# Latent attention heads in staggered order, sparse weight slots freed earlier, and a rotation that reads from PSUM

### What is the reference?

```python
def mla_mixer(h, ...):                       # layers 0 and 3: 8 heads, 128 + 64 (rotary) wide
    q = concat([q_nope, apply_rope(q_pe, cos, sin)])
    k = concat([k_nope, broadcast(apply_rope(k_pe, cos, sin))])
    return blocked_causal_softmax(q, k, v, (128 + 64) ** -0.5) @ w_out   # query blocks of 128

def second_block(x, ...):
    z = rms_norm_2(x, norm1_g) @ w_in
    q_n, kc, vc, ksl, vsl, kwn, vwn, g_nsa, dil, mg = split(z)
    # heads of 64: normed, and their first 16 features rotated
    # kc, vc: blocks of 32 tokens compressed to 31 by gelu(flat @ w1) @ w2
    y_nsa = nsa_attention(...)               # compressed, selected and window branch, gated by g_nsa
    y_dil = dilated_attention(dil, ...)      # dilations 1, 4, 16
    gm = sigmoid(mg)
    x = x + (gm[0] * (y_nsa @ w_up_nsa) + gm[1] * (y_dil @ w_up_dil)) @ w_o
    return x + peer(rms_norm_2(x, norm2_g), ...)   # expert keys: q [8 heads, 2 halves of 64] x 128 keys
```

### What was edited?

Latent attention: the rows of a head take the query blocks in the order 2, 0, 3, 1, and a head's last two rows stand between the first two rows of the next head. Where two rows that follow one another at an even place belong to different heads, TensorE issues both 128-row products first and then both 64-row products. VectorE's low half of a finished head comes at the start of its step.

Sparse stage: a slot is loaded again when GpSimd has made its lower half, and no longer when TensorE has used it (but for the slot that TensorE reads directly); ScalarE makes halves one slot further ahead. Cosine and sine are copied to PSUM banks 4 and 5, the spread inverse norms go to banks 6 and 7, and each operation of the rotation has one operand in PSUM; the spreads stand singly or in pairs in more places. The gates' slot (24 of 128 columns are now computed) comes ahead of the second token tile, and the norm of the compressed keys within that tile. A table of ScalarE is loaded ahead. The last six merge gates begin one step earlier in the dilated rows.

Experts: the key scores of the two halves alternate.

```diff
 ARENA = 52
+MLA_ORDER = (2, 0, 3, 1)
 MIXERS = ("mla", "sb", "ret", "mla")
 STAGES = tuple(s for i in range(LAYERS) for s in ((MIXERS[i], i), ("ffn", i))) + (("nsa", 4), ("peer", 4))
...
 MERGE_LATE = 16 - MERGE_EARLY
+COMPRESS_OUT = 20 + 4 + 4 * 4 + 1
 MERGE_BANK = 7
...
         def mla_rows():
             rows = []
-            for hd in range(MLA_H):
-                half = slice(64 * (hd % 2), 64 * (hd % 2) + 64)
-                for qb in range(TB):
-                    q = slice(qb * P, qb * P + P)
-                    n = (qb + 1) * P
-                    products = [(arena[:, hd, q], arena[:, 12 + hd, 0:n]),
-                                (arena[half, 8 + hd // 2, q], arena[half, 28, 0:n])]
-                    values = [(P, arena[:, 20 + 2 * kb:22 + 2 * kb, :]
-                               .rearrange("p a t -> p (a t)")[:, hd * P:hd * P + P]) for kb in range(qb + 1)]
-                    mask = const("mla", "causal")[:, (TB - 1 - qb) * P:T]
-                    rows.append(Row([Seg(products, n, mask, values)], None, None, hd, qb, True, True,
-                                    arena16[:, hd] if qb == TB - 1 else None, 0, P))
+            for step in range(MLA_H + 1):
+                for place in range(2):
+                    for hd, at in ((step - 1, place + 2), (step, place)):
+                        if not 0 <= hd < MLA_H:
+                            continue
+                        half = slice(64 * (hd % 2), 64 * (hd % 2) + 64)
+                        qb = MLA_ORDER[at]
+                        q = slice(qb * P, qb * P + P)
+                        n = (qb + 1) * P
+                        products = [(arena[:, hd, q], arena[:, 12 + hd, 0:n]),
+                                    (arena[half, 8 + hd // 2, q], arena[half, 28, 0:n])]
+                        values = [(P, arena[:, 20 + 2 * kb:22 + 2 * kb, :]
+                                   .rearrange("p a t -> p (a t)")[:, hd * P:hd * P + P]) for kb in range(qb + 1)]
+                        mask = const("mla", "causal")[:, (TB - 1 - qb) * P:T]
+                        rows.append(Row([Seg(products, n, mask, values)], None, None, hd, qb, True, True,
+                                        arena16[:, hd] if at == TB - 1 else None, 0, P))
             return rows
         def nsa_pairs():
...
                 end = at + slots_of((kind, layer))
-                freed = s_used if n == 0 or kind == "nsa" else s_wlow
+                freed = s_used if n == 0 else s_wlow
                 if kind == "ffn" and layer < last_layer:
...
                         late(c)
+                if kind == "nsa":
+                    again = end - slots_of((kind, layer)) + COMPRESS_OUT + RING
+                    stream(at, again, freed)
+                    one(again, s_used)
+                    at = again + 1
                 stream(at, end, freed)
                 at = end
...
                 for i in range(len(rows) + lag + 2):
-                    if i < len(rows):
-                        for sg in rows[i].segs:
+                    alone = i % 2 or rows[min(i + 1, len(rows) - 1)].group == rows[min(i, len(rows) - 1)].group
+                    if i < len(rows) and not (i % 2 and rows[i].group != rows[i - 1].group):
+                        beside = [rows[i]] if alone else [rows[i], rows[i + 1]]
+                        for n, r in enumerate(beside):
+                            g = seen["seg"] + n
+                            if g - base_seg >= 3:
+                                pe.wait_ge(s_masked, seen["mask"] + g - base_seg - 2)
+                            (a, b), keys = r.segs[0].products[0], r.segs[0].keys
+                            nc.tensor.matmul(ps[:, g % 3, 0:keys], a, b, start=True, stop=False)
+                        for r in beside:
                             g = seen["seg"]
-                            if g - base_seg >= 3:
-                                pe.wait_ge(s_masked, seen["mask"] + g - base_seg - 2)
-                            for k, (a, b) in enumerate(sg.products):
-                                mm = nc.tensor.matmul(ps[:, g % 3, 0:sg.keys], a, b, start=(k == 0),
-                                                      stop=(k == len(sg.products) - 1))
-                            mm.then_inc(s_score, 1)
+                            (a, b), keys = r.segs[0].products[1], r.segs[0].keys
+                            nc.tensor.matmul(ps[:, g % 3, 0:keys], a, b, start=False, stop=True).then_inc(s_score, 1)
                             seen["seg"] += 1
...
                         gi = group_of.index(r.group)
-                        if r.qb == 0 and r.start and gi >= 2:
+                        if r.qb == MLA_ORDER[0] and gi >= 2:
                             pe.wait_ge(s_o, base_group + gi - 1)
...
                         pe.wait_ge(s_rr, 2)
-                    if units[0] >= 4:
-                        pe.wait_ge(s_rope, units[0] - 2)
+                    if units[-1] >= 2:
+                        pe.wait_ge(s_rope, units[-1] - 1)
                     for u in units:
...
                         own = slice(32 * (u % UNITS % 4), 32 * (u % UNITS % 4) + 32)
-                        nc.tensor.matmul(ps[:, 4 + u % 4, 0:n], spreads[own, lo:lo + P], y[own, 5, 0:n],
+                        nc.tensor.matmul(ps[:, 6 + u % 2, 0:n], spreads[own, lo:lo + P], y[own, 5, 0:n],
                                          start=True, stop=True).then_inc(s_spread, 1)
-                turns = iter(range(0, UNITS, 2))
+                turns = iter(range(UNITS))
                 def some_turns(n):
-                    for _ in range(n):
-                        u = next(turns)
-                        spread((u, u + 1), T)
+                    if n:
+                        spread([next(turns) for _ in range(n)], T)
                 first_tiles()
...
                     else:
-                        some_turns((0, 0, 1, 1)[s])
+                        some_turns((0, 0, 2, 1)[s])
                 token_tiles(after_first)
...
                         linear(inputs, 1)
-                        some_turns(1)
+                        some_turns((1, 1, 2, 1)[2 * kind + m])
                         b = bank()
...
                         compressed = seen["tile"]
+                        some_turns((1, 1, 0, 1)[2 * kind + m])
                         linear(inputs, 1)
+                        some_turns((2, 1, 2, 1)[2 * kind + m])
                 linear(inputs, 1)
+                some_turns(1)
                 w = ring[:, slot(), :]
...
                 linear(inputs, 1)
-                token_tiles(lambda s: some_turns((1, 1, 1, 0)[s]))
-                wait(s_sq, "sq", 1)
-                pe.wait_ge(s_rope, UNITS)
-                nc.tensor.matmul(ps[0:32, 6, 0:N_CMP], window[:, STATS:STATS + 32], y[:, 7, 0:N_CMP],
-                                 start=True, stop=True).then_inc(s_stat, 1)
                 b = bank()
...
                     for k in range(C):
-                        mm = split_tokens(b[:, tb * P:tb * P + P], w, slice(k * P, k * P + P), h16[:, k],
+                        mm = split_tokens(b[:, tb * P:tb * P + 24], w, slice(k * P, k * P + 24), h16[:, k],
                                           slice(tb * P, tb * P + P), k == 0, k == C - 1)
                 mm.then_inc(s_used, 1)
-                spread((UNITS,), N_CMP)
+                def after_second(s):
+                    if s == 1:
+                        wait(s_sq, "sq", 1)
+                        pe.wait_ge(s_rope, UNITS)
+                        nc.tensor.matmul(ps[0:32, 6, 0:N_CMP], window[:, STATS:STATS + 32], y[:, 7, 0:N_CMP],
+                                         start=True, stop=True).then_inc(s_stat, 1)
+                    if s == 2:
+                        spread((UNITS,), N_CMP)
+                token_tiles(after_second)
                 pe.wait_ge(s_evac, seen["tile"])
                 pe.wait_ge(s_rope, UNITS + 1)
                 def merge_half(i, half):
-                    if not 1 <= i <= MERGE_LATE:
+                    if i >= MERGE_LATE:
                         return
...
                         pe.wait_ge(s_evac, t0 + head_tiles(("q", m)))
-                        for c in range(2):
-                            b = bank()
-                            half = slice(64 * c, 64 * c + 64)
-                            for tb in range(TB):
+                        banks = [bank(), bank()]
+                        for tb in range(TB):
+                            for c, b in enumerate(banks):
+                                half = slice(64 * c, 64 * c + 64)
                                 mm = nc.tensor.matmul(b[:, tb * P:tb * P + P], arena[half, m, tb * P:tb * P + P],
                                                       keys[half, :], start=True, stop=True)
-                            mm.then_inc(s_tile, 1)
+                                if tb == TB - 1:
+                                    mm.then_inc(s_tile, 1)
```

(51 more changed lines are left out.)

### Where does the old version spend its time?

One profiled execution on the slowest core, in us unless ns is written; L12 is line 12 of the kernel. 1 busy time (PEld: TensorE's weight loads), 2 busy tenths in 40 slices (PEclk: granted clock), 3 DMA queues, 4 the chain that ended last, 5 costly groups with the idle time before them and its releaser, 6 DMA issues.

```text
span 4308.0 us, 69467 instructions
## 1 busy us (share of the span) xinstructions
PE 4095.3 (95%) x25436; PEld 2282.6 (53%) x25436; DVE 2355.4 (55%) x4761; ACT 2473.3 (57%) x3441; POOL 1978.1 (46%) x1149
## 2 busy tenths in 40 slices
PE   7999999899999999999999999889999999999999
PEld 4554464454464446446554464355455656556555
DVE  6764231674263436535551132663599986685774
ACT  5567445767454546754667455565566555556544
POOL 3145444454443335434144344401355658759667
PEclk9989999999999999999999999999999999999999
DMA  4456322056322224722023322301234557759668
GB/s 189 167 185 235 102 86 79 20 195 230 98 94 81 79 79 156 273 98 84 25 89 102 102 90 93 113 6 35 95 118 161 206 191 273 283 200 324 236 226 294
DMA packets 160504, 623.76 MB, mean 145 GB/s; under 512 B 17824, under 2 KB 17952, under 8 KB 156800
## 3 DMA queue, kind: packets, MB, share of 16 engines
q1 hardware_dynamic: 123120, 483.65, 32.7%
q0 software_dynamic: 37136, 136.74, 8.5%
HBM read 618.22 MB, written 2.10 MB: 144 GB/s over the span
## 4 chain that ended last, share of the span: by engine, by line
PE 40%; issue 28%; POOL 17%; DVE 10%; DMA 4%; ACT 2%; POOLq 0%; ACTq 0%; DVEq 0%; SPq 0%
POOL halves L688 13%; PE ps L985 10%; PE ps L986 10%; PE ps L987 10%; POOL rows L777 3%; DMA rows<-v_rows,h 2%; DVE rows L3307 1%; PE ps L919 1%; PE ps L920 1%; PE ps L921 1%; DMA rows<-u_rows,h 1%; PE ps L1690 1%; PE ps L1046 1%; DVE rows L3306 1%; DVE rows L3441 1%
## 5 line engine op out<-in xcount | busy, mean ns | idle before, releaser
L688 POOL TENSOR_TENSOR halves<-ring,halves 128x1024 f16<-128x1024 f32 x718 | 1577.3, 2200 | 2101.4 <-ACT halves L1807 1869.9
L985 PE MATMUL ps<-h,halves 128*128 128x512 f16 (+1 forms) x2688 | 971.0, 361 | 21.9 <-POOL halves L688 12.0
L986 PE MATMUL ps<-h,halves 128*128 128x512 f16 (+1 forms) x2688 | 970.8, 361 | 0.0
L987 PE MATMUL ps<-h,halves 128*128 128x512 f16 (+1 forms) x2688 | 970.1, 361 | 0.0
L1795 ACT ACTIVATE ring<-ring 128x1024 f32<-128x1024 f32 x718 | 754.1, 1051 | 264.1 <-PE ps L987 133.9
L985 PE MATMUL ps<-rows,halves 128*128 128x512 f16 (+2 forms) x2320 | 811.7, 353 | 58.4 <-POOL halves L688 44.7
L1807 ACT ACTIVATE halves<-ring 128x1024 f16<-128x1024 f32 x718 | 758.9, 1057 | 103.8 <-issue 40.9
L986 PE MATMUL ps<-rows,halves 128*128 128x512 f16 (+2 forms) x2320 | 811.0, 352 | 0.0
L987 PE MATMUL ps<-rows,halves 128*128 128x512 f16 (+2 forms) x2320 | 810.6, 352 | 0.0
L985 PEld LDWEIGHTS ps<-h,halves 128*128 128x128 f16 x2688 | 264.1, 98 | 293.1 <-issue 36.0
L987 PEld LDWEIGHTS ps<-h,halves 128*128 128x128 f16 x2688 | 264.1, 98 | 266.6 <-issue 7.3
(11 more groups left out here) (345 smaller groups left out, 5982.5 us busy)
## 6 DMA issues: line engine op xcount, KB each, us to landing
ring<-wstream SPq DMA_DIRECT2D x718, 512.0 KB, 3.3
rows<-ada SPq DMA_DIRECT2D x96, 768.0 KB, 4.7
rows<-ada_first SPq DMA_DIRECT2D x24, 1024.0 KB, 5.9
x<-x_in POOLq DMA_DIRECT2D x1, 2048.0 KB, 14.1
rows<-u_rows,h POOLq DMA_INDIRECT x128, 5.6
rows<-v_rows,h POOLq DMA_INDIRECT x128, 6.2
out<-x SPq DMA_DIRECT2D x8, 256.0 KB, 2.9
rows<-phase_nsa SPq DMA_DIRECT2D x1, 1600.0 KB, 6.7
```

The lines of the kernel that those rows point to most:

```text
L688: nc.gpsimd.tensor_tensor(halves[:, j % RING, 1, :], ring[:, j % RING, :], halves[:, j % RING, 0, :], ALU.subtract).then_inc(s_wlow, 1)
L985: nc.tensor.matmul(out_, high, act16[:, 0, :], start=first, stop=False)
L986: nc.tensor.matmul(out_, high, act16[:, 1, :], start=False, stop=False)
L987: return nc.tensor.matmul(out_, low, act16[:, 0, :], start=False, stop=last)
```

### How fast was the old version?

| | |
|---|---|
| time, median of 3 runs | 4313.19 us (4310.54 to 4313.63) |
| profiled execution | 4309.82 us |
| its span | 4308.0 us |
| TensorE matmuls (PE) | 4095.3 us busy, 95% |
| TensorE weight loads (PEld) | 2282.6 us, 53% |
| VectorE (DVE) | 2355.4 us, 55% |
| ScalarE (ACT) | 2473.3 us, 57% |
| GpSimd (POOL) | 1978.1 us, 46% |
| mean granted TensorE clock | 0.981 |

### What happened to the run time?

Faster: a run takes 0.62% less time than it did.

| | before | after |
|---|---|---|
| median | 4311.86 us (4308.46 to 4313.63, 4 runs) | 4282.99 us (4280.53 to 4285.70, 4 runs) |
| span of the profiled execution | 4308.0 us | 4278.7 us |
| ratio of the runs | | 0.9938, 95% interval 0.9926 to 0.9951 |

The account below looks back on a forecast made before the run. TensorE, busy for 95% of the span, was taken as the bound. Latent layers 5 + 8, sparse projections 15 and expert keys 2 summed to 30 us; slightly discounted, that gave 4286 us, between 4270 and 4301.

Parts of the forecast that it names:

- the sum of the forecast: Whole kernel: 5 us and 8 us in latent attention, 15 us sparse projections, 2 us expert keys, 30 us together, discounted slightly.
- The sparse term: Sparse projections: 15 us, from TensorE's waits for weight halves and the last rotation and from clock granted back.
- 12 us of waits: Sparse projections: TensorE's waits of 8.2 us for weight halves and 8.2 us for the last rotation shrink by 12 us.
- 3 us of clock: Sparse projections: clock granted back to TensorE, whose mean clock was 0.90, gives 3 us.
- the wait for the last rotation: Sparse projections: 8.2 us, shortened by the second token tile beside the compressed keys and a rotation operand in PSUM.
- The latent term: Latent attention: rotary products hide behind longer ones in 14 pairs; 8 us in layer 3, 5 us in layer 0.
- the loads of modulation weights: Latent attention, layer 0: VectorE already waits 13.6 us for these weights, which may hold the end back; so 5 us.
- The experts' keys: Experts: key scores in alternate halves of the array, 2 us.
- The merge gates: Dilated rows: the gates move fill from the rows' end to their start, 0 us.
- The way to the other side: Latent pairs wait for masks (8 us lost, 8 us not won), GpSimd lengthens the rotation wait by half: 4325 us; slower 0.03.

### Why was the prediction right, with parts that missed in both directions?

The forecast was 4286 us (4270 to 4301); 4283.0 was measured against 4311.9 before, a gain of 28.9 us where the sum of the forecast was 30. The sign, the time, the main place (the sparse projections) and the mechanism there (waits taken away and clock granted back) were right; the sizes of the terms were not, and their errors cancelled. That the sum came so near is luck.

**The main cause.** Of the 28.9 us, 24.0 were won in the sparse projections, between the first spread of an inverse norm and the first attention row (129.9 to 105.9 us), because TensorE hardly stands still there any more and its clock no longer falls. Before, it was idle for 20.3 us: 10.9 in four waits of 2.7 us for GpSimd's weight halves, 8.2 for the last rotation, 1.2 at the start of attention. Now it is idle for 2.2 us. And right behind each of the four waits for halves, and in and behind the wait of 8.2 us, the granted clock of the kernel before was 0.50, the level of 1.2 GHz (PEclk):

```profile
core 0: us, PE busy (x) PEld busy (x) DVE busy (x) ACT busy (x) POOL busy (x), PEclk, DMA share, GB/s
2698.70:2702.00 3.30, 3.30 (x10) 1.21 (x8) 3.23 (x6) 3.22 (x4) 2.31 (x1) 0.50 0.12 48
2715.80:2719.10 3.30, 3.30 (x9) 1.22 (x8) 3.24 (x5) 2.25 (x4) 2.24 (x2) 0.50 0.22 91
2732.80:2736.10 3.30, 3.21 (x8) 1.17 (x9) 3.23 (x6) 2.42 (x4) 2.13 (x1) 0.50 0.40 151
2749.90:2753.20 3.30, 2.89 (x7) 1.04 (x8) 3.23 (x6) 2.82 (x4) 2.45 (x3) 0.50 0.42 165
2797.70:2804.40 6.70, 3.46 (x33) 3.43 (x34) 3.36 (x4) 1.74 (x3) 1.10 (x1) 0.50 0.01 2
```

TensorE was busy for 16.2 us in these rows; at full clock that is half, so the low clock cost about 8 us (an estimate). With the 18.1 us of idle time, about 3 us for the gates' slot (24 of 128 columns; at the pace of its last matmuls before, 0.056 us each at full clock, its 96 would have taken 5.4 us, and they take 2.5) and 5.6 us lost to the spreads, which mostly run singly now (10.1 to 15.7 us), that makes 23.5 of the 24.0 us.

**What the rotation in PSUM is worth.** VectorE rotates 18 head pairs while GpSimd makes the lower halves of the weights. With both operands in SBUF its operations all but stood still while GpSimd worked: the same 128x512 addition took 2.64 us when it began just behind a subtraction of GpSimd and 0.69 us when GpSimd was idle. With cosine, sine and the turned part in PSUM every operation with two inputs has one of them in PSUM, and all of these took 0.68 to 0.70 us, beside GpSimd too. With the operands alone moved back to SBUF, the stretch took 122.4 us and the kernel 4299.9 us, 16.9 more (median; three of its seven runs were only some 12 us above). With GpSimd's subtractions cut to 64 of 1024 columns on top of that, the stretch took 106.0 us with all operands in SBUF. So in the changed kernel the rotation's freedom from GpSimd is worth 16.5 us. It is not shown that it brought 16.5 of the 24.0: those 16.5 us stand in waits that the kernel before did not have. TensorE waited 11.6 us, in three waits, to write a spread, since the spreads share two banks where they had four. Slow operations with four banks were not tried in the changed kernel. The Trainium skill has this rule: by "SBUF — State Buffer", section "Who interferes with whom", a VectorE instruction with two SBUF inputs contends with a GpSimd instruction that reads SBUF, and one with at most one SBUF input, outside VectorE's two-port modes, does not; the traces agree, with 1203 ns on average against 687 ns for the two kinds in one run.

**The sparse term: 15 us forecast, 24.0 measured.** It was the sum of 12 us of waits and 3 us of clock, and both were too small: 18.1 us of idle time and about 8 us of clock were won. I had read the waits for halves from a window that began after one of them, 8.2 in place of 10.9 us, and then discounted the sum; for the 3 us of clock the forecast gives no working. The narrower gates' slot and the single spreads had no term. With the slots loaded late again, three waits of 1.4 us and one of 2.5 us came back, the clock stayed at 1.00, and the stretch took 6.6 us more; before, it was 0.50 behind each wait of 2.7 us. With the rotation in SBUF it was 0.50 at the waits of 6.2 and 4.2 us, and the mean was 0.94. What makes the difference between those waits was not looked for.

**Which part removes the wait for the last rotation.** The forecast gave it to the new order, with the second token tile beside the compressed keys, and named the PSUM operand as a help. The new order is not needed for it: with the order alone put back the projections took 2.1 us more and no wait stood ahead of the norm of the compressed keys. But none stood there with the slow rotation and the new order either. What all these runs keep is the new place of the spreads, which the forecast did not name. Before, VectorE had waited 17.5 us for a spread and then had six pairs left; the last two spreads ran side by side at 2786.3 us, in the second token tile. In the changed kernel the last spread of a pair ran at 2747.5 us, ahead of that tile. The first two rows are of the kernel before, the third of the changed one:

```profile
2774.76 0.01 DVE L3256 LOAD_MASK_SELECT rows<-rows  x1 [17.48 <-PE ps L1499]
2786.28 1.13 PE L1499 MATMUL ps<-rows 32*128 32x512 f32 x4
2747.53 1.12 PE L1517 MATMUL ps<-rows 32*128 32x512 f32 x2
```

The rotation then ended at 2752.2 us, 15 us ahead of the norm. So the earlier spreads are the likeliest cause, but they were not put back in any run. Slow operations had their part in the old wait: the six pairs took 26.0 us where an undisturbed pair took 3.4 us, some 5.5 of the 8.2 us (an estimate from the same trace). The forecast for the run with the rotation in SBUF, that VectorE had slack since it waited 46.3 us for spreads before, failed as well: an average of idle time said nothing of the two moments at which TensorE needed a bank.

The three parts, each taken back alone, cost 6.6 us (slots), 16.5 us (rotation) and 2.1 us (order). That this comes to 25.2 us is no check on the 24.0: the places of the spreads and the narrower slot stayed in all three runs, and the waits were not those of before.

**The latent term: 13 us forecast, 6.7 measured.** The mechanism was right: 64-row products in the two halves of the array run side by side (four passes of 512 and 384 columns in 1.12 us, where 128-row passes of the same widths took 1.67 us), and TensorE's own work shrank by 8.6 us in layer 0 and 9.4 us in layer 3, where 8 was forecast. The Trainium skill, "TensorE: Matmul & The Clock Gate", section "The mechanism" of its part on packing, says that tiles of the array on different rows overlap; the trace agrees with that 1.12 us. What failed is the step from TensorE's work to time. With the heads staggered, only two rows lie between the last row of a head and the first row of the next head but one, which writes its output to the same PSUM bank, where four lay between before, and TensorE waited 9.9 us in 12 waits for VectorE to empty it. With a third bank for these outputs layer 3 took 63.1 us in place of 68.4, 10.0 less than before, which is the forecast's 8 and more. Layer 0 did not follow: 72.1 us with the third bank (at a mean clock of 0.98), 71.2 without, 73.2 before. With the old rows and product order put back the two layers took 73.2 us each, as before. I forecast that VectorE could follow there, at 73 of 103 us busy, and put the risk on the loads of modulation weights. Those loads were not it: the 13.6 us that VectorE waited for them before lie behind the latent rows, not in them, and among its waits in the changed kernel's rows there are only some for ScalarE and TensorE. With the third bank TensorE waited 6.6 us for ScalarE's copies of transposed rows. That the longer VectorE steps between the rows (16.4 us more work than in layer 3) cause this is likely but was not tried by taking them out.

**The experts' keys: 2 us forecast, none measured.** The key scores and the tiles between them ran from 3106.3 to 3150.4 us before and from 3075.9 to 3116.6 us after, 3.4 us shorter. But TensorE then waits for VectorE, which chooses the experts: that wait grew from 6.2 to 10.1 us. The work was saved where TensorE was not the limit. This step was argued from TensorE's share alone.

**The merge gates: 0 forecast, and the attention rows took 1.4 us more** (194.8 to 196.2 us), which is less than the 6.0 us between two runs of the same attention code; nothing can be said of so small a part.

**The way to the other side did not come about.** It was that two score banks filled at once would make TensorE wait for VectorE's masks. That wait was 0.9 us once in each layer, in the traces of the changed kernel.

### What carries over to other kernels?

When VectorE works beside GpSimd, look in the timeline for one operation with two durations, and give it an operand in PSUM; then ask which wait that ends, and check it against the last link of the chain, not against VectorE's idle time. Look also at what feeds that chain: here 17.5 us of it went by in waiting for a small matmul that stood late in TensorE's order. A part taken out of the changed kernel is priced in that kernel, with its banks and its order; that price is not its share of the gain. Read the granted clock right behind each wait, as a mean over the stage hides what a wait costs. A saving in TensorE's own work counts only as far as the banks it writes come free: staggering rows shortens the distance between the last use of a bank and its next, so count the rows in between, and move a bank to where the distance shrank. Terms of a sum should each be held against the wait that ends last in their stretch, as the experts' keys show.

### What did the runs show of the hardware?

The contention of VectorE and GpSimd is nearly a full stop, not a slowdown: an addition that began 0.03 us after GpSimd's subtraction of 2.12 us took 2.64 us, and ended 0.55 us after it, not much under its own 0.69 us. GpSimd is held now and then too: its subtractions took 2.12 to 2.67 us with the rotation in SBUF, and 2.12 to 2.15 us with it in PSUM. The turn within 32 partitions (a shuffle, one input) took 0.73 us whatever GpSimd did.

A stretch with the same instructions took 196.2 us in one run and 202.2 us in another, at mean clocks of 0.96 and 0.92. Between kernels that differ by a few us, the stretch that was changed says more than the whole time.
